# A row gather with its twelve buffers divided eight to four, wide weight pieces, and last v rows in u buffers

### What is the reference?

```python
for i in range(DEPTH):                           # DEPTH = 2
    h = rmsnorm(x, norm_mix[i])
    proj = h @ w_in[i]                           # 1024 x 3088
    ...                                          # o_da, o_sc, o_g from columns of proj
    mixed = jnp.concatenate([o_da, o_sc, o_g], axis=-1)
    x = x + mixed @ w_out[i]                     # 1024 x 1024
    x = x + peer(rmsnorm(x, norm_ffn[i]), ...)

def peer(xn, w_q, keys1, keys2, u, v):           # u, v: 16384 x 1024 each
    ...                                          # 8 heads x 16 experts for every token, gates by softmax
    def block(args):                             # 128 tokens
        xb, eb, gb = args
        ub = jnp.take(u, eb, axis=0)
        hb = jax.nn.gelu(jnp.einsum('tkd,td->tk', ub, xb), approximate=False)
        vb = jnp.take(v, eb, axis=0)
        return jnp.einsum('tk,tkd->td', gb * hb, vb)
```

### What was edited?

The twelve row buffers are divided eight for u and four for v, with new lags; v rows 500 to 507 of the 512 go into u buffers that the last dot products have left. The reciprocal of the softmax sum is taken at the third last pick of a head, and the head's weights are formed ahead of the next dot product instead of after two more. In stages 1 to 3 the first four pieces of `w_in` and the four of `w_out` are 256 rows x 1,024 columns (still 1 MB) and serve two PSUM banks at once; some slots of the mixer move with them.

```diff
-RING = 6
-RING_V = 6
+RING = 8
+RING_V = 4
-LAG_V, LAG_DIAG, LAG_SUM = 18, 19, 21
+LAG_V, LAG_DIAG, LAG_SUM = 21, 16, 19
+def in_u_row(n):
+
+    return SHARED + RING_V <= n < SHARED + RING_V + RING
+def u_turn(n):
+
+    return STAGES * PICKS + n - SHARED - RING_V
+def v_turn(n):
+
+    return n if n < SHARED + RING_V else n - RING
...
+            def wide_piece(outs, piece, first, last):
+
+                n = halves.n
+                halves.add(1)
+                s = n % NHALF
+                pe.wait_ge(h_ready[s], 16 * (n // NHALF + 1))
+                wk = wh[:, s, :].rearrange("p (k c n) -> p k c n", k=2, c=2)
+                for k in range(2):
+                    for c in range(2):
+                        ins = nc.tensor.matmul(outs[c], h1[:, 2 * piece + k, :], wk[:, k, c, :],
+                                               start=first and k == 0, stop=last and k == 1)
+                        if k == 0 and c == 0:
+                            free_half(ins)
+                held[0] = h_free[s]
+                return ins
...
-                yield from chunk(0, "p0")
-
-                def decayed_keys():
-                    yield "kdn"
-                    pe.wait_ge(dve_pe, from_dve.add(1))
-                    transposes("kdT", [kd[:]])
-
-                yield from chunk(1, "p1", decayed_keys)
+                pair = []
+                for n, name in enumerate(("p0a", "p0b", "p1a", "p1b")):
+                    yield name
+                    if n == 0:
+                        pair = [act_bank("p0"), act_bank("p1")]
+                    ins = wide_piece(pair, n, n == 0, n == 3)
+                ins.then_inc(filled[0], 2)
+                yield "kdn"
+                pe.wait_ge(dve_pe, from_dve.add(1))
+                transposes("kdT", [kd[:]])
...
+                    if k == 0 and u:
+                        weight(u - 1)
                     dot(n)
-                    if k == 0 and u:
-                        share(u - 1)
-                    if k == 1 and u:
-                        weight(u - 1)
+                    if k == TOPK - 2:
+                        share(u)
...
-                if n >= RING_V:
-                    pool.wait_ge(v_used, n - RING_V + 1)
-                if n - RING_V >= SHARED:
-                    pool.wait_ge(v_added, n - RING_V - SHARED + 1)
+                if in_u_row(n):
+                    pool.wait_ge(u_used, u_turn(n) - RING + 1)
+                    ready = u_ready[u_turn(n) % RING]
+                else:
+                    m = v_turn(n)
+                    before = m - RING_V + (RING if m >= SHARED + 2 * RING_V else 0)
+                    if before >= 0:
+                        pool.wait_ge(v_used, before + 1)
+                    if before >= SHARED:
+                        pool.wait_ge(v_added, before - SHARED + 1)
+                    ready = v_ready[m % RING_V]
```

More of the change, by code:

```diff
@@ L199 @@
     "intra": 69, "sc2": 72, "inter": 74, "sm1": 75, "sc3": 80, "gstats": 82, "convz": 83, "sm2": 84, "conv": 86,
-    "sm3": 89, "stats": 95, "stats2": 96, "o0a": 101, "o1a": 104, "sum2": 104, "normed2": 107, "hT2": 109,
+    "sm3": 89, "stats": 96, "stats2": 97, "o0a": 104, "o1a": 104, "sum2": 104, "normed2": 107, "hT2": 109,
     "tokens": 19, "final": 20, "pre": 24, "early": 28, "mul0": 50, "mul1": 61, "mul2": 74, "mul3": 87}
 ACT_AT = {
[1 row of a table removed]
[1 row of a table added]
     "p1b": 47, "trq": 56, "p5b": 58, "trk": 59, "lam": 60, "sc0": 66, "wts": 66, "sc1": 69, "av0": 71, "p2b": 73,
@@ L222 @@
 BASE = [-PE_AT["qs0"] - 2, -6] + [PICKS * (i - 1) for i in range(2, STAGES + 1)]
-FOR_ACT = ["hT0", "hT1", "p4", "gT", "p0", "kdT", "p1", "qT", "p5", "kT", "a0", "p2", "o0", "a1", "p3", "o1", "ogT", "cT",
+FOR_ACT = ["hT0", "hT1", "p4", "gT", "p0", "p1", "kdT", "qT", "p5", "kT", "a0", "p2", "o0", "a1", "p3", "o1", "ogT", "cT",
            "a2", "o2", "a3", "o3", "oT", "xT0", "xT1", "q0", "t0", "s0", "q1", "t1", "q2", "s1", "t2", "q3", "s2", "t3", "s3"]
@@ L328, in program, with v_place @@
         opening_parts = mixer_parts(urow[:, 0:2, :].rearrange("p a n -> p (a n)"))
+        def v_place(n):
+            return urow[:, u_turn(n) % RING, :] if in_u_row(n) else vrow[:, v_turn(n) % RING_V, :]
         kept_place = [arena[:, NHALF * HALF:2 * SLOT]]
@@ L1256, in stage @@
                         pe.wait_ge(took[0], acted(i, "ogT"))
-                    outs.append(dve_bank())
-                    half_chunk(outs[c], 1, first=1)
+                        outs = [dve_bank(), dve_bank()]
+                    wide_piece(outs, 2 + c, c == 0, False)
                     yield f"{('av', 'pv')[c]}3"
@@ L1267, in stage @@
                         pe.wait_ge(took[0], acted(i, "oT"))
-                    half_chunk(outs[c], 0, first=1).then_inc(filled[1], 1)
+                    ins = wide_piece(outs, c, False, c == 1)
+                ins.then_inc(filled[1], 2)
                 yield "hT2"
@@ L1316, in weighted_row @@
                 pe.wait_ge(diag_ready, n + 1)
-                pe.wait_ge(v_ready[n % RING_V], 16 * (n // RING_V + 1))
+                if in_u_row(n):
+                    pe.wait_ge(u_ready[u_turn(n) % RING], 16 * (u_turn(n) // RING + 1))
+                else:
+                    pe.wait_ge(v_ready[v_turn(n) % RING_V], 16 * (v_turn(n) // RING_V + 1))
                 for half in range(1 if n >= SHARED else 2):
                     ins = nc.tensor.matmul(pb[:, 2 * t + half, :], diag[:, n % DIAGS, :],
-                                           vrow[:, n % RING_V, half * CH:(half + 1) * CH],
+                                           v_place(n)[:, half * CH:(half + 1) * CH],
                                            start=n % PICKS == 0, stop=(n + 1) % PICKS == 0 or half == 1 and n + 1 == SHARED)
@@ L2576, in first_block @@
                         added(STAGES - 2)
-                share(heads - 1)
                 weight(heads - 1)
@@ L2580, in first_block @@
                 for n in range(SHARED, STAGES * PICKS):
-                    dve.wait_ge(v_ready[n % RING_V], 16 * (n // RING_V + 1))
+                    if in_u_row(n):
+                        dve.wait_ge(u_ready[u_turn(n) % RING], 16 * (u_turn(n) // RING + 1))
+                    else:
+                        dve.wait_ge(v_ready[v_turn(n) % RING_V], 16 * (v_turn(n) // RING_V + 1))
                     if n > SHARED:
                         dve.wait_ge(v_added, n - SHARED)
-                    V.scalar_tensor_tensor(out=x[:, NT - 1, CH:D], in0=vrow[:, n % RING_V, CH:D],
+                    V.scalar_tensor_tensor(out=x[:, NT - 1, CH:D], in0=v_place(n)[:, CH:D],
                                            scalar=wgt[:, (heads - 1) % 4, n % TOPK:n % TOPK + 1], in1=x[:, NT - 1, CH:D],
@@ L3457, in stage @@
                 taken(gT[:, :, :], blocks(2))
-                yield "p0b"
-                copied(0)
                 for c in range(2):
@@ L3462, in stage @@
                     decays(c)
+                yield "p0b"
+                copied(0)
+                yield "p1b"
+                copied(1)
                 yield "kdn"
                 taken(kdn[:], wide(P))
-                yield "p1b"
-                copied(1)
                 yield "trq"
@@ L3986, in gather_v @@
                     pool.wait_ge(toep_stored, 16)
-                if n >= RING_V:
-                    pool.wait_ge(v_used, n - RING_V + 1)
-                if n - RING_V >= SHARED:
-                    pool.wait_ge(v_added, n - RING_V - SHARED + 1)
+                if in_u_row(n):
+                    pool.wait_ge(u_used, u_turn(n) - RING + 1)
+                    ready = u_ready[u_turn(n) % RING]
+                else:
+                    m = v_turn(n)
[5 more added lines that the diff above has]
+                    ready = v_ready[m % RING_V]
                 G.indirect_dma_start(
-                    out=vrow[:, n % RING_V, :], out_offset=None, in_=table_v,
+                    out=v_place(n), out_offset=None, in_=table_v,
                     in_offset=bass.IndirectOffsetOnAxis(ap=eid[:, u % 4, k:k + 1], axis=0)
-                ).then_inc(v_ready[n % RING_V], 16)
+                ).then_inc(ready, 16)
             def first_block():
@@ L4086, in _, with wide_half @@
             halves = [0]
+            def wide_half(mat, piece):
+                n, s = halves[0], halves[0] % NHALF
+                halves[0] += 1
+                sp.wait_ge(h_free[s], n // NHALF)
+                src = mat[2 * piece * P:2 * (piece + 1) * P, 0:2 * CH].rearrange("(k p) n -> p k n", p=P)
+                sp.dma_start(wh[:, s, :].rearrange("p (k n) -> p k n", n=2 * CH), src).then_inc(h_ready[s], 16)
             def half(mat, c, part, piece, i):
@@ L4118, in first_block @@
                     for n, piece in enumerate(pieces):
-                        half(mats[piece[0]], piece[1], piece[2], piece, i)
+                        if i and (piece[0] == "o" or piece[0] == "p" and piece[1] < 2):
```

(3 more changed lines are left out.)

### What does the profiler show before the change?

How to read it: one execution, slowest core, us unless ns; L and a number is a source line. 1 busy time by engine, 2 the same in 40 slices (tenths; PEclk the granted TensorE clock), 3 DMA queues, 4 the chain that set the end, 5 groups by cost and what they waited for, 6 DMA issues and landing times.

```text
span 3117.5 us, 32793 instructions
## 1 busy us (share of the span) xinstructions
PE 2839.3 (91%) x11360; PEld 1701.1 (55%) x11360; DVE 1906.9 (61%) x4102; ACT 860.9 (28%) x2130; POOL 1262.6 (41%) x1159
## 2 busy tenths in 40 slices
PE   8789888898888998968878998999999999999998
PEld 4334333343333443423323677998676775986675
DVE  4576756767557676656653335564675774763674
ACT  3232212222122221212211232222342442231342
POOL 1287766877857778676773002332000000000000
PEclk9999999999999899999999999999999999999999
DMA  6899999999999999999997537575553653444561
GB/s 215 309 370 405 405 405 406 402 403 405 399 403 398 399 406 393 401 392 408 409 409 261 172 122 165 143 174 153 177 202 108 230 203 104 150 143 174 169 203 68
DMA packets 434112, 878.01 MB, mean 282 GB/s; under 512 B 54347, under 2 KB 218987, under 8 KB 433820
## 3 DMA queue, kind: packets, MB, share of 16 engines
q0 software_dynamic: 150112, 547.27, 44.7%
q1 hardware_dynamic: 280752, 328.32, 32.2%
q10 hardware_dynamic: 3084, 0.31, 0.1%
HBM read 874.66 MB, written 1.16 MB: 281 GB/s over the span
## 4 chain that ended last, share of the span: by engine, by line
PE 56%; DMA 20%; POOL 12%; issue 5%; DVE 4%; ACT 3%; SPq 1%; POOLq 0%; DVEq 0%; ACTq 0%
DMA arena<-in_peer_v,arena 16%; PE pb L1417 13%; PE pb L1319 9%; PE pb L1780 6%; POOL arena L3991 6%; PE pb L1499 5%; POOL arena L3978 5%; PE pb L811 5%; PE pb L1653 5%; DMA arena<-in_peer_u,arena 4%; PE pb L1469 2%; PE pb L1650 2%; PE pb L720 2%; ACT arena L3656 2%; PE pb L1333 1%
## 5 line engine op out<-in xcount | busy, mean ns | idle before, releaser
L1319 PE MATMUL pb<-arena,hT 128*128 128x512 f32 x2016 | 969.6, 614 | 201.9 <-DMA arena<-in_peer_v,arena 176.5
L1319 PEld LDWEIGHTS pb<-arena,hT 128*128 128x128 f32 x2016 | 365.4, 193 | 732.8 <-issue 650.0
L2497 DVE CUSTOM_DVE_ANT_0 arena<-arena,xn 128x1024 f32<-128x1024 f32 x410 | 507.7, 1240 | 343.3 <-DMA arena<-in_peer_u,arena 342.3
L3991 POOL DMA_INDIRECT arena<-in_peer_v,arena x512 | 564.5, 1103 | 229.2 <-issue 117.0
L3978 POOL DMA_INDIRECT arena<-in_peer_u,arena x512 | 544.6, 1064 | 196.9 <-issue 145.5
L3901 POOL TENSOR_TENSOR st<-st,mhalf 128x1 f32<-128x1 f32 (+1 forms) x46 | 33.5, 728 | 1204.2 <-DVE st L1990 897.3
L811 PE MATMUL pb<-arena,hT 128*128 128x512 f32 x752 | 344.2, 600 | 7.7 <-ACT arena L3291 2.8
L1417 PE MATMUL pb<-arena 128*128 128x256 f32 x1280 | 285.3, 380 | 4.5 <-ACT arena L3622 3.3
L1417 PEld LDWEIGHTS pb<-arena 128*128 128x128 f32 x1280 | 242.7, 190 | 42.2 <-issue 9.2
L811 PEld LDWEIGHTS pb<-arena,hT 128*128 128x128 f32 x752 | 140.5, 191 | 175.9 <-issue 163.2
L1417 PE MATMUL pb<-arena,hT 128*128 128x256 f32 x960 | 221.2, 381 | 2.1 <-ACT hT L3217 2.1
(11 more groups left out here) (420 smaller groups left out, 3601.0 us busy)
## 6 DMA issues: line engine op xcount, KB each, us to landing
arena<-in_w_in SPq DMA_DIRECT2D x48, 1024.0 KB, 11.9
arena<-in_ffn_w_gate SPq DMA_DIRECT2D x44, 1024.0 KB, 5.5
arena<-in_ffn_w_up SPq DMA_DIRECT2D x44, 1024.0 KB, 8.1
arena<-in_ffn_w_down SPq DMA_DIRECT2D x44, 1024.0 KB, 10.1
arena<-in_attn_w_in SPq DMA_DIRECT2D x72, 512.0 KB, 7.0
arena<-in_ret_w_in SPq DMA_DIRECT2D x16, 2048.0 KB, 8.1
arena<-in_peer_w_q SPq DMA_DIRECT2D x28, 1024.0 KB, 11.7
arena<-in_w_out SPq DMA_DIRECT2D x16, 1024.0 KB, 11.7
```

The lines of the kernel that those rows point to most:

```text
L1319: ins = nc.tensor.matmul(pb[:, 2 * t + half, :], diag[:, n % DIAGS, :], vrow[:, n % RING_V, half * CH:(half + 1) * CH], start=n % PICKS == ...
L2497: V.tensor_tensor_reduce(out=row, in0=row, in1=xn[:, n // PICKS % NT, :] if n < first else pflat[:, 0:D], scale=1.0, scalar=0.0, op0=ALU.m ...
L3991: G.indirect_dma_start(out=vrow[:, n % RING_V, :], out_offset=None, in_=table_v, in_offset=bass.IndirectOffsetOnAxis(ap=eid[:, u % 4, k:k ...
```

### How long did it take before?

| what | value |
|---|---|
| median of three runs | 3126.06 us |
| the profiled execution | 3119.3 us, span 3117.5 us |
| TensorE, VectorE, ScalarE, Pool busy | 91%, 61%, 28%, 41% |
| gathered rows (indirect DMA) | 547.27 MB, 44.7% of the 16 DMA engines' span |
| direct transfers | 328.32 MB, 32.2% |
| chain that ended last | TensorE 56%, DMA 20%, Pool 12%, issue 5%, VectorE 4% |

### What was predicted before the run?

The prediction took the DMA engines to bound the kernel while it gathers rows. Its terms were 3126 - 6 (end) - 3 (wide pieces) - 2 (opening) = 3115 us, with a range of 3104 to 3129 us.

### Faster or slower?

The edit cost 4.8% of the run time.

The changed kernel took 3271.17 us (median, 3269.45 to 3282.02) against 3124.47 us before: ratio 1.0485, 95% interval 1.0472 to 1.0498, 147 us slower. The second block after the gathers takes 1438 us instead of 1433 us; the gathers themselves end near 1827 us instead of 1683 us, and there lies the loss.

A forecast was written before the change was run, and what follows sets the result against it.

The forecast's parts named there:

- the shifted lags: In the gather stretch: they change only waits of TensorE, ScalarE and VectorE, which cost nothing now, so should bring nothing.
- The slower way that the prediction named: During gathers: with four v buffers, a held-back v gather delays the next u gather; one microsecond per head makes 3147 us.
- The gain at the end: Last head's v rows: twelve of the last sixteen on their way before the weights exist, 6 us back.
- The wide pieces: Weight pieces during gathers: 24 MB moved in rows of 4 KB instead of 2 KB, estimated to give 3 us.
- The opening: Between 170 and 190 us, at 307 GB/s: eight u buffers may give 2 us.

### Why was the prediction wrong?

The forecast was 3115 us, faster; the kernel took 3271 us.

**The step that failed is the one that put the shifted lags at nothing: waits of TensorE, ScalarE and VectorE, it said, cost nothing while the DMA engines are full.** The lags decide whether the DMA engines stay full. Before, Pool issued v row n - 18 at pick n while TensorE summed row n - 21: three picks, about 7.7 us at 2.56 us a pick, ahead in program order. The change issues row n - 21 and sums row n - 19: two picks behind. TensorE runs its rows and the mixer's products in one order, so the products strewn between the rows came late by the wait for a row. ScalarE, VectorE and, through a square root in its own order, Pool waited for those products, and while Pool waited it issued no gathers. Between 240 and 1640 us it waited for VectorE 52.5 us ahead of square roots (8.2 us before) and 47.7 us for the numbers of a head's experts (9.0 us before). DMA traffic between 300 and 1500 us fell from 402 to 361 GB/s.

Four kernels, all with the rest of the change, part the lags (of the v gather, the diagonal and the sum) from the division of the buffers (medians in us; the kernel before took 3120.7):

| buffers for u and v | old lags 18, 19, 21 | new lags 21, 16, 19 |
|---|---|---|
| six and six | 3124.47 | 3348.98 |
| eight and four | 3190.88 | 3271.17 (the change) |

The new lags cost 225 us with six and six buffers and 80 us with eight and four. With six and six and everything else of the change kept, the time against before was 1.0012, 1.0007 and 0.9993 in the three kernels whose v gather lies three picks ahead of its sum, 1.0227 at none ahead and 1.0731 at two behind. The third of the fast ones has the change's own sum and diagonal lags, 19 and 16, and only the v lag lowered from 21 to 16. So with these buffers neither the earlier sum nor the earlier diagonals cost anything; the v gather's place behind the sum does.

It costs where the mixer is strewn between the picks. With six and six buffers and the new lags the rate was 326 GB/s between 1300 and 1500 us, but 409 GB/s, with the DMA engines full, between 1700 and 1850 us, in the last stage. No mixer is strewn there, only early products of the second block, and nothing that Pool does between its gathers waits for them.

**The slower way that the prediction named, four v buffers that hold Pool back, is real, but it is not what made this kernel slow.** It was put at one microsecond a head, 32 us in all. With the old lags the division eight to four took 3190.88 us, ratio 1.0223, some 70 us, and Pool's wait for TensorE to release v buffers rose from 75.1 to 177.7 us. A v buffer comes round after four picks, 10.2 us at 2.56 us a pick; in that kernel a landing took 7.5 us (median) and the sum of a row takes 2 us, so little is left for a late sum. (That this thin margin is the reason is argued, not tested.) With the change's own lags, though, the same division made the kernel 78 us faster: Pool's wait for v buffers rose from 34.3 to 114.1 us, but its wait for VectorE to release a u buffer fell from 220.5 to 8.3 us. The division takes away part of the harm that the lags do, and harms where the lags are right. Whether eight and four buffers do better with a v gather three picks ahead of a sum at lag 19 was not tried.

**The gain at the end, put at 6 us by twelve of the last sixteen v rows on their way before the last weights, did not come.** When the last dot product ended, at 1794.4 us, Pool had 19 v rows still to issue, so none of the last sixteen was on its way; in the kernel before it had 13 left and three were. The prediction even took six for granted there, because six buffers existed. The rows bound for u buffers stand in Pool's order behind seven that need a v buffer, and Pool issues each of those only when TensorE has used one, about every 2.56 us until the last weights exist. From the end of the last dot product to the first instruction behind the last sum it took 34.7 us (1794.4 to 1829.09) instead of 27.4 us (1656.8 to 1684.19): 7 us more, not 6 less. The transfer rate right after the last dot product was 234 and 276 GB/s, hardly better than the 156 and 325 GB/s before. The v lag and the buffer count both set how many rows are left. With six and six buffers and the old lags 13 were left and the stretch took 27.7 us; a v lag of 21 in place of 18, with the other lags old, left 16 (31.3 us), the division alone left 16 (29.4 us), and a v lag of 16 with the change's other lags left 11 (24.2 us). An earlier v gather, the opposite of what the change does, is what shortened this stretch.

**The wide pieces, put at 3 us, gave nothing, and the stretch behind that estimate was misread.** With six and six buffers and the old lags, a kernel that has the wide pieces took as long as the one before (ratio 1.0012), and its rate over 300 to 1500 us was 402 GB/s like that of the kernel before, although 6,145 packets fewer were moved (434,112 to 427,967). The stretch between 1300 and 1400 us, whose 392 GB/s against 409 GB/s gave the estimate, holds weights of the second block, which the change does not touch. Where pieces of `w_out` are issued, from 1129 us on, the rate with rows of 2 KB was 406 GB/s already; with rows of 4 KB it was 407 GB/s. The kernel before, and the kernel with wide pieces, six and six buffers and the old lags:

```profile
1129.00:1185.00 56.00, 50.28 (x129) 22.30 (x128) 41.02 (x112) 13.21 (x35) 45.37 (x37) 1.00 1.03 406
```

```profile
1135.00:1191.00 56.00, 50.62 (x131) 22.58 (x129) 41.32 (x113) 13.09 (x35) 44.87 (x38) 1.00 1.02 407
```

**The opening, put at 2 us, gave nothing.** Between 170 and 190 us the rate rose from 307 to 352 GB/s, but over 119 to 240 us it fell from 380 to 342 GB/s. With the old lags and eight u buffers it was 379 GB/s over 119 to 240 us, so the eight u buffers themselves brought nothing there.

The Trainium skill, page "PSUM — Partial Sum Buffer", section "Engine vs sequencer instructions", says that the queues of ScalarE, VectorE and GpSimd are strict first in, first out. The trace agrees: Pool's gathers stood still from 413.69 to 423.65 us behind one square root of 1.42 us that waited for VectorE.

The Trainium skill, page "DMA: Bandwidth & Descriptors", section "Issuing engines are not separate DMA queues", says that transfers begun by different engines interleave on the same 16 DMA engines. The trace agrees: in the kernel before, gathers and weight pieces together fill them at 402 GB/s. When Pool issued less in the changed kernel, the weight pieces did not take up the room (311 GB/s between 390 and 440 us): SyncE, which issues them, waited 39.8 us there for TensorE to free a weight buffer.

### What carries over to other kernels?

A saturated resource stays saturated only while its requests are issued ahead of their use. Before a lag or a buffer count is changed, write down for each stream how many steps its issue lies ahead of its use in program order, in the kernel that works and in the changed one. The count is no threshold by itself: three picks are 7.7 us, less than the 11.1 us that a gathered row took to land in the kernel before, and still enough, probably because Pool also runs ahead in time by its free u buffers (its last u gather is issued at 1642.54 us, the dot product that reads it starts at 1655.58 us).

Where several engines interleave two streams of work in fixed orders, a wait for a late row is passed on to everything strewn between the rows, and back to the engine that issues them. An extra buffer helps only if the issuing engine reaches the transfer that would fill it; look at what stands ahead of it in that engine's order. And before a slow stretch is priced as a gain, check that the transfers in it are those that the change touches.

### What did the runs show of the hardware?

Median landing of a gathered v row, before and then after:

```profile
arena<-in_peer_v,arena POOLq DMA_INDIRECT x512, 11.1
```

```profile
arena<-in_peer_v,arena POOLq DMA_INDIRECT x512, 7.1
```

The landing time fell from 11.1 to 7.1 us in the slower kernel while the rate between 300 and 1500 us fell from 402 to 361 GB/s, so a short landing time was not a sign of faster DMA engines. The likely reading is that with fewer requests out each waits less; the number of requests out was not measured. Nor does the landing time rank the kernels: it was 7.5 us at 383 GB/s with eight and four buffers and the old lags, and 8.1 us at 335 GB/s with six and six and the new ones.
